# Order of one weight queue: gating weights before x pairs, and the third block's x before output and gate weights

**Profiler page.** One profiled execution on the slowest core, in us unless ns is written; L12 is line 12 of the kernel. 1 busy time (PEld: TensorE's weight loads), 2 busy tenths in 40 slices (PEclk: granted clock), 3 DMA queues, 4 the chain that ended last, 5 costly groups with the idle time before them and its releaser, 6 DMA issues.

```text
span 344.8 us, 5627 instructions; the slowest of 8 cores (341.0 to 344.8 us)
## 1 busy us (share of the span) xinstructions
PE 292.3 (85%) x1792; PEld 152.1 (44%) x1792; DVE 187.4 (54%) x350; ACT 122.1 (35%) x215; POOL 110.6 (32%) x161
## 2 busy tenths in 40 slices
PE   0328269996999996999999999999999999999940
PEld 0223134443444443444455444445555557776410
DVE  0321025356464641755778846557864567658972
ACT  2511024127353205624436343444615234242320
POOL 7390265123424213412225443112322122222210
PEclk9999859999999998999999999999999999999995
DMA  5999999999999982075113515101260101516223
GB/s 158 213 156 173 162 165 173 164 230 227 176 176 159 151 183 78 29 204 192 64 60 124 197 49 147 61 22 74 90 237 10 32 0 63 183 63 197 86 117 123
DMA packets 14157, 44.51 MB, mean 129 GB/s; under 512 B 1968, under 2 KB 2352, under 8 KB 13104
## 3 DMA queue, kind: packets, MB, share of 16 engines
q0 software_dynamic: 6624, 21.24, 34.9%
q1 hardware_dynamic: 7504, 22.91, 20.4%
HBM read 51.02 MB, written 8.85 MB: 174 GB/s over the span
## 4 chain that ended last, share of the span: by engine, by line
PE 53%; DMA 24%; DVE 8%; issue 5%; POOL 3%; another core or an unknown queue 3%; ACT 1%; DVEq 1%; POOLq 0%; SPq 0%; ACTq 0%
PE pb L477 32%; PE pb L704 12%; DMA win_bf<-win_l 12%; DMA wada<-wada_l 11%; PE pb L592 5%; DVE ob L802 2%; DMA xc<-x_p 2%; PE pb L403 1%; PE pb L656 1%; PE pb L814 1%; POOL xa L314 1%; DVE ob L723 1%; DVE ob L720 1%; DVE ob L721 1%
## 5 line engine op out<-in xcount | busy, mean ns | idle before, releaser
L477 PE MATMUL pb<-hT,win_bf 128*128 128x512 bf16 (+3 forms) x680 | 127.6, 344 | 3.6 <-ACT tmp L550 2.0
L477 PEld LDWEIGHTS pb<-hT,win_bf 128*128 128x128 bf16 x680 | 66.4, 98 | 60.0 <-issue 6.3
L704 PE MATMUL pb<-wout_bf,yT 128*128 128x512 bf16 (+1 forms) x256 | 58.2, 379 | 1.3 <-POOL yT L676 1.2
L477 PE MATMUL pb<-hT,wh 128*128 128x512 bf16 (+3 forms) x280 | 54.8, 357 | 2.8 <-DVE hT L423 2.8
L676 POOL TENSOR_TENSOR yT<-tmp,tmp 128x512 bf16<-128x512 f32 (+3 forms) x20 | 22.0, 1100 | 67.2 <-DVE tmp L666 38.6
L551 POOL TENSOR_TENSOR yT<-tmp,tmp 128x512 bf16<-128x512 f32 (+3 forms) x20 | 23.7, 1186 | 59.5 <-DVE tmp L546 40.7
L733 ACT ACTIVATE junk<-ob 128x1024 bf16<-128x1024 f32 (+1 forms) x16 | 16.9, 1057 | 70.7 <-DVE ob L723 57.4
L477 PEld LDWEIGHTS pb<-hT,wh 128*128 128x128 bf16 x280 | 27.8, 100 | 27.8 <-issue 7.7
L532 DVE SCALAR_TENSOR_TENSOR tmp<-spad,pv,tmp 128x512 f32<-128x512 f32 (+2 forms) x40 | 26.7, 667 | 20.4 <-ACT tmp L525 13.1
L704 PEld LDWEIGHTS pb<-wout_bf,yT 128*128 128x128 bf16 (+1 forms) x256 | 23.9, 98 | 28.9 <-issue 1.9
L592 PE MATMUL pb<-wv_bf,hT 128*128 128x512 bf16 (+1 forms) x136 | 30.3, 379 | 0.0
(11 more groups left out here) (88 smaller groups left out, 263.5 us busy)
## 6 DMA issues: line engine op xcount, KB each, us to landing
y_p<-ob SPq DMA_DIRECT2D x15, 512.0 KB, 2.7
xc<-x_p SPq DMA_DIRECT2D x14, 512.0 KB, 6.8
wada<-wada_l POOLq DMA_DIRECT2D x6, 1024.0 KB, 34.1
xa<-x_p POOLq DMA_DIRECT2D x10, 512.0 KB, 36.3
win_bf<-win_l POOLq DMA_DIRECT2D x17, 256.0 KB, 40.5
xa<-x_p SPq DMA_DIRECT2D x8, 512.0 KB, 5.1
wout_bf<-wout_l POOLq DMA_DIRECT2D x2, 1024.0 KB, 55.6
wh<-winh_l POOLq DMA_DIRECT2D x4, 256.0 KB, 25.9
```

Source lines behind the costliest of these rows:

```text
L477: ii = pe.matmul(bk.t[:, 0:B.N], lhsT=wsl(m, k), rhs=hT[B.h][:, k, 0:B.N], start=(k == 0), stop=(k == 7))
L704: ii = pe.matmul(bk.t[R, :], lhsT=yT[B.y][:, k, ti * 128:ti * 128 + P], rhs=wout_bf[:, n, k, :], start=(k == 0), stop=(k == 7))
```

**Old kernel.**

| | before |
|---|---|
| median of 3 runs | 347.27 us (346.55 to 347.93) |
| profiled execution, its own time | 346.61 us |
| span of its slowest core | 344.8 us (all cores 341.0 to 344.8) |
| TensorE matmuls busy | 292.3 us, 85% |
| VectorE / ScalarE / GpSimd busy | 54% / 35% / 32% |
| software queue (weights and first x tiles) | 21.24 MB |

**Computes.**

```python
mod = silu(c) @ w_ada + b_ada                 # shift, scale, gate
h = rms_norm(x, g_norm) * (1 + scale) + shift
p = h @ w_in                                  # h_a b_a c_a z_a (512 each), u_b v_b z_b (512 each)
s_pad = concatenate([conv_buf, c_a * h_a])
y_a = b_a * dwconv3(s_pad) * silu(z_a)
v_n = layer_norm(v_b)                         # chunks of 128 positions, 8 heads
y_b = u_b * (tril(w_s) @ v_n + b_s) * silu(z_b)
y = x + gate * (concatenate([y_a, y_b]) @ w_out)
return rms_norm(y, g_final), ...              # and conv states, and v_n of the samples
```

**Change tried.** Two moves in the order in which GpSimd puts loads into its queue; nothing else differs. `win_dma(i)` loads one weight block of 128 output columns (256 KB read), `prep_load` one x tile (512 KB), the two `wout` loads and `wada_dma(4, 0)`, `wada_dma(5, 1)` 1 MB each.

```diff
     load("pool", Wt[:].rearrange("p h t -> p (h t)"), wsT[:, :], "Wt")
-    prep_load(B1, 0, buf=4, q="pool")
-    prep_load(B1, 1, buf=5, q="pool")
-    win_dma(16)
-    win_dma(17)
-    prep_load(B1, 2, buf=6, q="pool")
-    prep_load(B1, 3, buf=7, q="pool")
-    for i in range(18, 24):
+    for g in range(2):
+        win_dma(16 + 2 * g)
+        win_dma(17 + 2 * g)
+        prep_load(B1, 2 * g, buf=4 + 2 * g, q="pool")
+        prep_load(B1, 2 * g + 1, buf=5 + 2 * g, q="pool")
+    for i in range(20, 24):
         win_dma(i)
+    for i in range(2):
+        prep_load(PB[2], i, q="pool")
     for n in range(2):
         load("pool", wout_bf[:, n, :, :].rearrange("p k c -> p (k c)"), wout_l[n], ("wout", n))
     wada_dma(4, 0)
     wada_dma(5, 1)
-    for i in range(2):
-        prep_load(PB[2], i, q="pool")
```

**Predicted.** The prediction took TensorE's almost unbroken chain of matmuls from 88 us on to set the end around the change. It summed 347.3 - 3.3 (third block) - 0.3 (first block) = 343.7 us, range 341.5 to 346.2.

**Effect.** The edit saved 0.62% of the run time.

| | before | after |
|---|---|---|
| median, 14 runs each | 347.03 us | 345.23 us |
| ratio | | 0.9938, 95% interval 0.9918 to 0.9957 |
| profiled execution, its own time | 346.61 us | 344.56 us |
| spans of the eight cores | 341.0 to 344.8 us | 340.1 to 342.7 us |
| TensorE matmuls busy, slowest core | 292.3 us | 292.4 us |

The account below looks back on a forecast made before the run.

Parts of the forecast that it names:

- The third block's hole closes: Third block: earlier x pair removes TensorE's 2.93 us stop and 1.15 us of slower matmuls; up to 4.1 us, counted 3.3.
- The gate weights stay in time: Gate weights land 6 to 8 us later, at about 130 us, still before the gate matmuls, which start some 4 us earlier.
- The first block gains 0.3 us: First block: weight waits of 1.12 and 0.40 us go, last x tile delays square and transposes about 1.5 us; 0.3 saved.
- the half per cent: Whole kernel: faster by over 0.5% with chance 0.80, within 0.5% 0.16, slower by over 0.5% 0.04.

**Why the prediction was right in its direction and too large in its size.**

**The main cause of the gain** is the third block's first x pair, which now lands before TensorE needs it: at 97.4 to 100.8 us instead of 127.5 to 131.6, some 31 us earlier where 20 were forecast. In the traces of the change the stretch from the second block's start to the gate matmuls fell from between 35.4 and 40.0 us, depending on the core, to 35.4 us on every core. With the pair's move alone the kernel took 0.9974 and 0.9964 of the time before, on two chips; with the weights' move alone 1.0011, no gain. With the pair moved ahead of only 1 MB instead of 4 it took 0.9976: the moment of landing counts, not the bytes passed.

**The third block's hole closes** (forecast: up to 4.1 us, counted as 3.3): the mechanism was right, and on the core it was read from more came back than the 4.1 us, namely 4.60 us, by the stretch (40.04 to 35.43 us). The step that failed is taking that core's hole for the kernel's gain. The time is that of the slowest core of eight, and the hole was 4.60 us on the slowest core, 0.6 to 2.4 us on four others and absent on three. Taking each core's own hole from its own span of before leaves 342.3 us on the slowest (core 4: 344.1 - 1.82), which is 2.5 us below 344.8; the span measured after is 342.7, the ratio says 2.15 us. The other cores of the same trace would have brought the forecast to about this. How close it comes is partly luck, since a single execution does not carry such a sum: on a later trace of the order of before the same subtraction gives 2.1 us (344.6 to 342.5), where the runs on that chip gave 0.8 us with both moves and 1.2 us with the pair's move alone; and on a trace of the order of before with the last residual loads cut it gives 0.0, where the runs gave 0.7.

**The gate weights stay in time** (forecast: landing at about 130 us): right. The last of them land at 128.0 to 132.2 us, before at 125.0 to 129.0, and no core waits for them: their matmuls start at 135.3 to 137.1 us, and the stretch up to these is the same 35.4 us on all.

**The first block gains 0.3 us** (forecast: the gating weights come sooner, the last x tile 1.5 us later): in the mean it gained nothing (the second block starts at 100.55 us before, 100.60 after). The trade was seen, its parts were not, and they were read on one core: three of the eight waited for no weights there even before, but 1.8 to 2.5 us for normalised rows. On the gain side one more wait was hidden under another name: before, TensorE stood 2.04 us ahead of the first gating weights, a wait put down to ScalarE, which however had ended at 79.81 us while TensorE started at 80.13. After, the same matmuls start at 78.65, while that ScalarE instruction still lies ahead at 79.73; so it was not what they waited for. That the weights were is read from two other cores, where the same wait, of 1.22 and 2.62 us, is put down to them. These are the rows of before, timeline of core 2:

```profile
79.21 0.60 ACT L550 ACTIVATE tmp<-pb 128x512 f32<-128x512 f32 x1
...
80.13 3.61 PE L477 MATMUL pb<-hT,win_bf 128*128 128x512 bf16 x16 [2.04 <-ACT tmp L550]
```

On the mean of the cores the first gating group does start 0.86 us earlier after the change (79.49 against 80.35 us), and all of it is lost again before the second block. An x tile has a square, a root, a scaling and a transpose between its landing and its use, weights have nothing; TensorE now waits 1.12, 1.17 and 1.04 us for those rows. In this pair of traces, whichever goes second is waited for. Over all ten traces the second block begins at 99.37 to 100.60 us in the mean with the weights ahead and at 99.66 to 100.56 without; the times show no gain from it: 1.0011 with the weights' move alone, and on one chip both moves took 345.06 us against 344.33 with the pair's move alone.

**What stays open** is the size from chip to chip. Both moves gave 0.9938 in the comparison that the forecast was made for and 0.9978 (0.9956 to 0.9999) on the chip of a later one. The changed kernel took nearly the same time in both, 345.2 and 345.1 us; it is the kernel before that took 347.0 us in the one and 345.5 in the other. So it is also luck that the forecast came as near as it did: the change gained 0.6% in the comparison it was made for but only 0.2% on the later chip, under the half per cent that it expected to pass with a chance of 0.80. The largest hole was 4.6 us in the trace of the first and 2.2 us in that of the second, which fits; but in the mean of the eight cores the hole was 1.5 and 1.4 us, so the difference hangs on one core of one execution, and the holes are not shown to be the cause. Cutting the residual loads behind the last block's wait (part of the residual sum left out) took the kernel to 0.9952 with both moves and 0.9972 without: the moves are worth no more without that wait (0.2%), so the rest of the forecast does not hide there.

**What to carry to other kernels.**

Where the time is the slowest core's, read a hole on every core before counting it: closing it cannot be counted as the hole of the slowest core, since the next core then sets the end. Read it in more than one execution too: taking each core's own hole from its span gave 2.5 us where 2.15 were measured, but 2.1 for 0.8 to 1.2 and 0.0 for 0.7 in two other traces. In this queue, exchanging two loads that are both needed at once only exchanged the waits; moving a load past one that has slack removed a wait, and only as much earliness as the wait was long paid. Where a named releaser ended before the wait did (here by 0.32 us), look for a transfer.

**What the runs showed of the hardware.**

After short stops of TensorE its granted clock fell on some cores and not on others, in the same kernel. Windows of the changed kernel (length, TensorE busy, granted clock, DMA share, GB/s), core 1 and then core 7:

```profile
84.00:86.00 2.00, 0.83 (x12) 0.80 1.11 289
86.00:88.00 2.00, 2.00 (x9) 0.50 1.05 177
```
```profile
84.00:86.00 2.00, 0.64 (x10) 1.00 1.02 249
86.00:88.00 2.00, 1.57 (x14) 1.00 1.11 173
```

Core 1 had stood 1.12 and 1.17 us, was then granted 0.50 (the lower level, 1.2 GHz), and its 16 matmuls took 4.76 us instead of 3.62. Core 7 had stood 1.12 and 0.67 us and kept 1.00 (2.4 GHz), and so did cores 0, 3 and 5 with the same stops within 0.01 us; yet cores 2 and 4, also with the same, fell and took 5.19 and 5.30 us. Before the change the third block's hole on the slowest core had such a fall behind it (core 2):

```profile
134.00:136.00 2.00, 2.00 (x10) 0.50 0.72 233
```

Of the 4.77 us for 16 matmuls there 1.15 were the clock's and no wait. Between 78 and 100 us the clock fell on 22 of 32 cores in the four traces with the weights ahead, and on 19 of 48 in the six with x ahead. That this is why the first move returns nothing is not shown: in the trace with the most falls (both moves on the later chip, seven of eight cores) the second block began at 99.91 us in the mean, and with the pair's move alone on that chip and one fall at 100.56.

The Trainium skill, "TensorE: Matmul & The Clock Gate", Part 1, says that the clock has only these two states and that matmuls of 512 columns then start 426.7 or 215.7 ns apart. The traces agree for the upper state: 3.45 us for 16 at 2.4 GHz (the next instruction starts 3.45 us after the group does), 216 ns each; no row shown here has the lower spacing by itself.

The same kernel differs between its eight cores by several us of span in one execution (3.8 before, 2.6 after), though all run the same program: in the start of the second block (99.36 to 101.50 us before), in the landing of one x pair (127.5 to 131.6 us), and, by 1 to 2 us, in one wait for the residual x in the tail. The tail's wait is not bound to a core: it was on cores 1, 2 and 4 before and on 1, 3, 4 and 7 after. After, these four are also the cores that reach the gate matmuls last (136.12 to 137.13 us, the others by 135.83), so lateness and the tail's wait may go together; that was not tried.
